# W_in's pooled columns multiplied by w_pool ahead, and the shift row computed by a stationary operand of two columns

### What does this kernel compute?

```python
h = rmsnorm(x, norm1_gain) * (1.0 + scale1) + shift1          # scale1, shift1 from silu(c) @ w_ada + b_ada
proj = h @ w_in                                               # columns: q 512 | k, v 256 | p 512
q, k, v, p = split(proj)
attn_out = sliding_window_attention(q, k, v, ...)             # window 128, 8 query heads, 2 kv heads
# pooling: 4 groups of 128 channels, windows 2, 4, 8, 16
mixed[:, g] = mean of the last w_g rows of p[:, g] - p[:, g]
y = einsum('bsgc,gcd->bsgd', mixed, w_pool)                   # one 128x128 matrix per group
pool_out = y.reshape(B, S, 512) * pool_scale
merged = concat(rmsnorm(attn_out, gain), rmsnorm(pool_out, gain))
x = x + gate1 * (merged @ w_out)
# then h2 = rmsnorm(x) * (1 + scale2) + shift2 and a SwiGLU feed-forward with gate2
```

### What was edited?

1. The pooling acts along tokens and w_pool along channels, so the two commute: W_in's p columns are multiplied by w_pool before the projection (`fold_pool`, plain float32, eight pieces of 128 rows, result in PSUM, split from there into wi_hi and wi_lo). The product needs W_in's p columns transposed; they come in that form from a second input, `wt_p`, laid out on the host. w_pool is loaded early. W_in is split in 16 parts (p and qkv apart), in the order SPLITS. `scale_rows(1)` on ScalarE takes the place of VectorE's `scale_x(1)`.
2. The pooled product per tile (`pool_linear`) goes. ScalarE's copy of it becomes four copies of mix_p, scaled by pool_scale, at the end of the round before. GpSimd's multiplication of w_pool by pool_scale goes. In the middle rounds the transposes of p move ahead of those of q.
3. The shift: the stationary operand is [hi, lo], two columns, against wi_hi, and [hi], one column, against wi_lo. The two rows of the result are copied to SBUF by ScalarE, and a float32 product with ones over those two rows adds them and spreads them over the partitions (`spread_shift`).

```diff
+        SPLITS = (("p", 0), ("p", 1), ("p", 2), ("p", 3), ("qkv", 0), ("p", 4), ("qkv", 1), ("p", 5), ("qkv", 2), ("p", 6),
+                  ("qkv", 3), ("p", 7), ("qkv", 4), ("qkv", 5), ("qkv", 6), ("qkv", 7))
...
+            sp.dma_start(wpl[:, :, :], w_pool[0].rearrange("g c d -> c g d")).then_inc(wt_in[0], 16)
+            for i in range(KT // 2):
+                sp.dma_start(wi_raw[:, 2 * i:2 * i + 2, PC], wt_p[i].rearrange("c j g k -> c j (g k)")
+                             ).then_inc((*wt_in, *wt_xres_in)[i], 16)
             for j in range(KT):
-                sp.dma_start(wi_raw[:, j, :], win_d[j * P:(j + 1) * P, :]).then_inc(piece_in[j], 16)
-            load_xt(1)
+                sp.dma_start(wi_raw[:, j, QKV], win_d[j * P:(j + 1) * P, QKV]).then_inc(piece_in[j], 16)
+                if j == KT // 2:
+                    load_xt(1)
...
-                act.activation(sh_hi[:, ks], mod_col[:, 1, ks].unsqueeze(2).broadcast_to([P, KT // 2, P]), ACT.Copy
-                               ).then_inc(shhi_done, 1)
+                act.activation(sh[:, ks, 0], mod_col[:, 1, ks], ACT.Copy).then_inc(shhi_done, 1)
...
+                if part == "p":
+                    act.wait_ge(wp_ps, j + 1)
+                    act.activation(wi_hi[:, j, PC], bank(wp_bank(j)), ACT.Copy).then_inc(wi_hi_done, 1)
+                else:
+                    act.wait_ge(piece_in[j], 16)
+                    act.activation(wi_hi[:, j, QKV], wi_raw[:, j, QKV], ACT.Copy).then_inc(wi_hi_done, 1)
...
-                act.wait_ge(y_done, t + 1)
+                act.wait_ge(mixp_done, t + 1)
...
-                act.activation(mT[:, NPR:KT, :], bank4(7), ACT.Copy).then_inc(y_evac, 1)
+                for g in range(NP):
+                    last = act.activation(mT[:, NPR + g, :], mix_p[:, g, :], ACT.Copy, scale=vcol[:, PS + g:PS + g + 1])
+                last.then_inc(y_evac, 1)
...
+                dve.wait_ge(wi_hi_done, split(part, j))
+                cols, src = (PC, bank(wp_bank(j))) if part == "p" else (QKV, wi_raw[:, j, QKV])
+                dve.tensor_tensor(wi_lo[:, j, cols], src, wi_hi[:, j, cols].bitcast(F32), ALU.subtract
+                                  ).then_inc(wi_lo_done, 1)
...
-            keep_busy(10)
+            keep_busy(6)
+            def fold_pool(j):
+                wt_landed(pe, j // 2)
...
+                if j >= 5:
+                    pe.wait_ge(wi_lo_done, split("p", j - 5))
+                for g in range(NP):
+                    last = pe.matmul(bank4(wp_bank(j))[:, g, :], wi_raw[:, j, QW + KVW + g * P:QW + KVW + (g + 1) * P],
+                                     wpl[:, g, :], start=True, stop=True)
+                last.then_inc(wp_ps, 1)
             def project_first():
+                for j in range(4):
+                    fold_pool(j)
                 pe.wait_ge(hlo0_first, 1)
...
+                    if part == "p" and k < 4:
+                        fold_pool(k + 4)
...
-                        last = mm3(dst, sh_hi[:, k, :], sh_lo[:, k, :], wi_hi[:, k, cols], wi_lo[:, k, cols],
-                                   k == 0, k == KT - 1)
+                        pe.matmul(dst[0:2, :], sh[:, k, :], wi_hi[:, k, cols], start=k == 0, stop=False, skip_group_check=True)
+                        last = pe.matmul(dst[0:1, :], sh[:, k, 0:1], wi_lo[:, k, cols], start=False, stop=k == KT - 1,
+                                         skip_group_check=True)
+                        if part == 2 and k == 0:
+                            spread_shift(0)
+                        if part == 2 and k == 2:
+                            spread_shift(1)
...
+            def spread_shift(part):
+                dst, src = ((bank(5), shrow_q), (bank(6)[:, 0:KVW], shrow_kv), (bank(7), shrow_p))[part]
+                pe.wait_ge(shrow_done, part + 1)
+                pe.matmul(dst, ones[0:2, :], src[:, :], start=True, stop=True).then_inc(shift_ps, 1)
...
-            def pool_linear(t):
-                pe.wait_ge(mixp_done, t + 1)
-                pe.wait_ge(pT_evac, t + 1)
-                pe.wait_ge(wpl_done, 1)
-                for g in range(NP):
-                    last = pe.matmul(bank4(7)[:, g, :], wpl[:, g, :], mix_p[:, g, :], start=True, stop=True)
-                last.then_inc(y_done, 1)
...
+    w_p = arrays["in_w_in"][0][:, -len(WINDOWS) * P:]
+    arrays["in_wt_p"] = np.ascontiguousarray(w_p.reshape(-1, 2, P, len(WINDOWS), P).transpose(0, 4, 1, 3, 2))
```

More of the change, by code:

```diff
@@ L143, in build_program @@
         ada_in_raw = place("ada_in_raw", [P, KT, D], RAW)
-        sh_hi = place("sh_hi", [P, KT, P], RAW, F32R)
-        sh_lo = place("sh_lo", [P, KT, P], RAW + 4 * KB, F32R)
+        sh = place("sh", [P, KT, 2], RAW, F32R)
+        shrow_q = place("shrow_q", [2, QW], RAW + 4 * KB)
+        shrow_kv = place("shrow_kv", [2, KVW], RAW + 6 * KB)
+        shrow_p = place("shrow_p", [2, PW], RAW + 8 * KB)
         xs = place("xs", [P, 2, KT, P], XIN)
@@ L235, in build_program @@
         KG = QG + 1
-        NV = KG + 1
+        PS = KG + 1
+        NV = PS + NP
         SCALE1, SHIFT1, GATE1, SHIFT2, SCALE2, GATE2 = 1, 0, 2, 3, 4, 5
@@ L248, in build_program @@
         assert sum(FOLDS) == len(BG) * KT
-        PROBS_FIRST = range(1, NT - 2)
+        P_FIRST = range(1, NT - 2)
+        SHIFT_ROWS, SHIFT_SPREAD = (1, 2, 5), (3, 4, 6)
         HALF0 = (0, 1, 3, 5)
@@ L332, in build_program @@
         rel_out = sem("rel_out")
-        bias_in = sem("bias_in")
+        shrow_done = sem("shrow_done")
         bias_done = sem("bias_done")
-        wpl_done = sem("wpl_done")
+        wt_in = [sem(f"wt_in{i}") for i in range(2)]
+        wp_ps = sem("wp_ps")
         dve_chain = sem("dve_chain")
@@ L353, in build_program @@
         mixp_done = sem("mixp_done")
-        y_done, y_evac = sem("y_done"), sem("y_evac")
+        y_evac = sem("y_evac")
         score_done = sem("score_done")
@@ L367, in build_program @@
         rsm_done = sem("rsm_done")
-        xres_in = [sem(f"xres_in{b}") for b in range(2)]
+        wt_xres_in = [sem(f"wt_xres_in{b}") for b in range(2)]
         mhi_done, mlo_done = sem("mhi_done"), sem("mlo_done")
@@ L415, in first_view, with split, wt_landed, wp_bank @@
             return ada_in_raw[:, k, :]
+        PC = slice(QW + KVW, IN)
+        QKV = slice(0, QW + KVW)
+        SPLITS = (("p", 0), ("p", 1), ("p", 2), ("p", 3), ("qkv", 0), ("p", 4), ("qkv", 1), ("p", 5), ("qkv", 2), ("p", 6),
+                  ("qkv", 3), ("p", 7), ("qkv", 4), ("qkv", 5), ("qkv", 6), ("qkv", 7))
+        def split(part, j):
+            return SPLITS.index((part, j)) + 1
+        def wt_landed(eng, i):
+            if i < 2:
+                eng.wait_ge(wt_in[i], 32 if i == 0 else 16)
+            else:
+                eng.wait_ge(wt_xres_in[i - 2], 16)
+        def wp_bank(j):
+            return (5, 6, 7, 0, 1, 5, 6, 7)[j]
         def q_bank(t):
@@ L720, in square_qk, with shift_row, wi_high @@
                                ).then_inc(sqqk_done, 1)
+            def shift_row(part):
+                act.wait_ge(shift_ps, SHIFT_ROWS[part])
+                dst, src = ((shrow_q[:, :], bank(5)[0:2, :]), (shrow_kv[:, :], bank(6)[0:2, 0:KVW]),
+                            (shrow_p[:, :], bank(7)[0:2, :]))[part]
+                act.activation(dst, src, ACT.Copy).then_inc(shrow_done, 1)
             def keep_shift(part):
-                act.wait_ge(shift_ps, part + 1)
+                act.wait_ge(shift_ps, SHIFT_SPREAD[part])
                 dst, src = ((bqkv[:, 0:QW], bank(5)), (bqkv[:, QW:], bank(6)[:, 0:KVW]), (bp[:, :], bank(7)))[part]
                 act.activation(dst, src, ACT.Copy).then_inc(shift_done, 1)
[L727 to L737, removed]
+            def wi_high(part, j):
+                if part == "p":
+                    act.wait_ge(wp_ps, j + 1)
+                    act.activation(wi_hi[:, j, PC], bank(wp_bank(j)), ACT.Copy).then_inc(wi_hi_done, 1)
+                else:
+                    act.wait_ge(piece_in[j], 16)
+                    act.activation(wi_hi[:, j, QKV], wi_raw[:, j, QKV], ACT.Copy).then_inc(wi_hi_done, 1)
+            for n, (part, j) in enumerate(SPLITS):
+                wi_high(part, j)
+                if n == 0:
+                    h_high_first(0, xs0_first, hhi0_first)
+                if n == 2:
+                    h_high_first(1, xs_done, hhi_done)
+                if (part, j) == ("qkv", 5):
+                    scale_rows(1)
             act.wait_ge(rel_done, 1)
@@ L744, in _ @@
                               bass.AP(rel_dram.tensor, h * CHUNK * 3 * CHUNK + CHUNK - 1,
-                                      [[3 * CHUNK - 1, CHUNK], [2 * CHUNK * 3 * CHUNK, NPR], [1, P]])).then_inc(bias_in, 16)
+                                      [[3 * CHUNK - 1, CHUNK], [2 * CHUNK * 3 * CHUNK, NPR], [1, P]])).then_inc(const_in, 16)
             act.dma_start(invc[:, :, :], inv_count.partition_broadcast(P)).then_inc(const_in, 16)
```

(75 more changed lines are left out.)

20 lines of the change are left out of this document (8 added, 12 removed).

### What did one profiled run look like?

How to read it: one execution, slowest core, us unless ns; L and a number is a source line. 1 busy time by engine, 2 the same in 40 slices (tenths; PEclk the granted TensorE clock), 3 DMA queues, 4 the chain that set the end, 5 groups by cost and what they waited for, 6 DMA issues and landing times.

```text
span 949.2 us, 14119 instructions
## 1 busy us (share of the span) xinstructions
PE 925.3 (97%) x4388; PEld 771.2 (81%) x4388; DVE 789.1 (83%) x1203; ACT 522.3 (55%) x1012; POOL 270.5 (29%) x243
## 2 busy tenths in 40 slices
PE   5999999999999999999999999999999999999998
PEld 4887888878887778888888888888888888888886
DVE  7879999987789879797787968878797787978797
ACT  3236867676444747465464645546456463645543
POOL 0024444441100100605125070330705115070334
PEclk9999999999999999999999999999999999999999
DMA  9978454358255594754665455645655655555524
GB/s 353 402 241 284 160 175 137 112 180 276 77 155 177 185 346 139 272 210 179 221 212 187 177 209 196 258 154 190 232 205 192 221 196 202 177 196 202 220 88 178
DMA packets 96135, 193.97 MB, mean 204 GB/s; under 512 B 6512, under 2 KB 57440, under 8 KB 96096
## 3 DMA queue, kind: packets, MB, share of 16 engines
q1 hardware_dynamic: 90720, 182.02, 53.9%
q10 hardware_dynamic: 5376, 11.47, 3.5%
HBM read 176.30 MB, written 17.17 MB: 204 GB/s over the span
## 4 chain that ended last, share of the span: by engine, by line
PE 88%; DVE 4%; ACT 2%; DMA 2%; issue 1%; POOL 1%; ACTq 0%; SPq 0%; DVEq 0%; POOLq 0%
PE ps L2135 28%; PE ps L2137 27%; PE ps L2136 27%; DMA stage<-in_w_ada 1%; PE ps L2358 1%; PE ps L2233 1%; PE ps L2384 1%; DMA sq_m<-in_rel_bias_table 1%; PE ps L2173 1%; PE ps L2244 0%; DMA m_raw<-mixed_scratch 0%; PE ps L2223 0%; DVE acc L1366 0%; ACT s_sb L792 0%; DVE mod_col L1394 0%
## 5 line engine op out<-in xcount | busy, mean ns | idle before, releaser
L1301 POOL TENSOR_TENSOR x<-x,p1s 128x512 f32<-128x512 f32 x80 | 116.0, 1471 | 420.7 <-ACT p1s L998 420.1
L2135 PE MATMUL ps<-bs,ring 128*128 128x512 f32 x344 | 134.0, 390 | 0.8 <-DVE h_lo L1742 0.7
L2137 PE MATMUL ps<-bs,ring 128*128 128x512 f32 x344 | 133.9, 389 | 0.0
L2136 PE MATMUL ps<-bs,ring 128*128 128x512 f32 x344 | 133.9, 389 | 0.0
L1749 DVE TENSOR_TENSOR ring<-s,ring 128x512 fp32r<-128x512 f32 x88 | 69.7, 811 | 49.0 <-ACT ring L919 48.9
L2135 PE MATMUL ps<-h_hi,ring 128*128 128x512 f32 x272 | 106.1, 390 | 0.6 <-DVE h_lo L1742 0.6
L2136 PE MATMUL ps<-h_lo,ring 128*128 128x512 f32 x272 | 105.8, 389 | 0.0
L2137 PE MATMUL ps<-h_hi,ring 128*128 128x512 f32 x272 | 105.8, 389 | 0.0
L919 ACT ACTIVATE ring<-s 128x512 fp32r<-128x512 f32 x88 | 53.8, 623 | 66.5 <-PE ps L2137 66.5
L2135 PEld LDWEIGHTS ps<-bs,ring 128*128 128x128 f32 x344 | 64.6, 188 | 14.9 <-DVE h_lo L1742 1.1
L2136 PEld LDWEIGHTS ps<-bs,ring 128*128 128x128 f32 x344 | 64.6, 188 | 13.4
(11 more groups left out here) (293 smaller groups left out, 2333.7 us busy)
## 6 DMA issues: line engine op xcount, KB each, us to landing
bs<-bs_scratch SPq DMA_DIRECT2D x166, 512.0 KB, 6.1
stage<-in_w_ada SPq DMA_DIRECT2D x24, 512.0 KB, 6.2
raw_g<-in_w_gate SPq DMA_DIRECT2D x11, 1024.0 KB, 5.2
raw_u<-in_w_up SPq DMA_DIRECT2D x11, 1024.0 KB, 7.4
raw_d<-in_w_down SPq DMA_DIRECT2D x20, 512.0 KB, 4.2
ada_in_raw<-in_w_ada SPq DMA_DIRECT2D x16, 512.0 KB, 11.9
wi_raw<-in_w_in SPq DMA_DIRECT2D x8, 640.0 KB, 14.8
wo_raw<-in_w_out SPq DMA_DIRECT2D x8, 512.0 KB, 5.7
```

What stands on the lines that cost most here:

```text
L1301: pool.tensor_tensor(x1_half(t, 1), x1_half(t, 1), p1s[j][:, :], ALU.add).then_inc(pool_evac, 1)
L2135: pe.matmul(dst, s_hi, m_hi, start=start, stop=False, skip_group_check=onto)
L2136: pe.matmul(dst, s_hi, m_lo, start=False, stop=False, skip_group_check=onto)
L2137: return pe.matmul(dst, s_lo, m_hi, start=False, stop=stop, skip_group_check=onto)
```

### What were the times without the change?

| what | before |
|---|---|
| time, median of 3 runs | 950.38 us (949.46 to 950.44) |
| profiled execution: its own time | 951.0 us |
| profiled execution: span | 949.2 us, 14119 instructions |
| TensorE (PE) busy | 925.3 us, 97% |
| VectorE (DVE) busy | 789.1 us, 83% |
| ScalarE (ACT) busy | 522.3 us, 55% |
| GpSimd (POOL) busy | 270.5 us, 29% |
| chain that ended last | PE 88%, DVE 4%, ACT 2%, DMA 2%, issue 1%, POOL 1% |
| HBM | 176.30 MB read, 17.17 MB written, 204 GB/s over the span |

### What was expected?

The prediction took TensorE to bound most attention tiles, with VectorE nearly as full. Its terms, 3.0 + 0.5 - 1.2 = 2.3 us saved plus 0.9 for removed waits, gave 947.2 us, range 944.0 to 950.8.

### Faster or slower?

New time over old: 1.0051, so slower.

The changed kernel is slower. Beside six executions of the kernel before (median 950.41 us, 948.65 to 951.15) it took 955.21 us (953.67 to 956.40), a ratio of 1.0051 with a 95% interval of 1.0039 to 1.0064. Timed again later beside 19 others of the kernel before (951.35 us) it took 954.67 us, ratio 1.0034 (1.0022 to 1.0045). So the change costs 3.3 to 4.8 us where 3.2 us less were forecast.

The account below looks back on a forecast made before the run.

Parts of the forecast that it names:

- 0.9 us for waits removed: In the tiles' rounds: the new order of transposes removes waits, adding 0.9 us to the 2.3 us saved.
- The pooled product's removal: Attention tiles: 0.89 us of TensorE per tile, five on the chain, 4.5 us less 1.5 for VectorE; about 0.5 at the tail.
- the sentence on the other side: The opposing case: VectorE sets the tiles' pace, later start with ScalarE's four copies per tile costs 2.5 us, giving 952.9 us.
- The shift was to save 2.3 us: Shift on TensorE: products fall from 72 to 48, saving 4.6 us; three spreads add about 2.3; net 2.3 us saved.
- TensorE's later end of the first projection: Setup: 32 added products of w_pool and W_in end the first projection 2.3 us later, which the shift gives back.
- half of 7.1 less 1.7: Setup: half of 7.1 us of added products lies in TensorE's idle time; sparing the half clock is worth 1.7 us.
- The setup was to start VectorE's part 1.2 us later: Setup on VectorE: each wi_lo becomes two, so its second w_ada fold and the chain's transfer start about 1.2 us later.
- The half clock at 24 us was to go: Setup: the added products may spare TensorE's half clock of 24 to 26 us, worth 1.7 us.
- The strongest way to the other side: VectorE, already full, sets the tiles' pace, nothing of the products returns, later start with the copies costs 2.5 us: 952.9 us.
- A chance of 0.12 for a slower kernel: Whole kernel: probability 0.12 of slower by over 0.2%, beside 0.60 for faster by over 0.2% and 0.28 within 0.2%.

### Why was the prediction wrong?

**The main cause.** The change took 0.89 us of TensorE's work out of each tile's round, but put four ScalarE copies (1.26 us) of the pooled result ahead of that engine's evacuation of the transposed probabilities. With these copies alone put back beside the evacuations the kernel took 951.38 us instead of 954.67 to 955.21, level with the kernel before (ratio 1.0005, interval 0.9991 to 1.0018). In the new order TensorE waits 1.9 us for this evacuation in round 3, 1.2 us before the change and 0.6 us with the copies put back, and the first scores of that round start 1.5 us later than with the copies put back. VectorE waits for them and for the k,v columns, 1.2 us in all, and, 19.3 of 20 us busy, can't make it up. TensorE, ahead of it from then on, waits again, 2.0 us at 203 us. Behind these waits the granted clock can fall to half: in both profiled executions of the changed kernel behind the second, in one of the two behind the first as well.

The step of the prediction that failed is the one that added 0.9 us for waits removed and had no term for the copies' place in ScalarE's order: TensorE's waits from 60 to 215 us rose from 5.0 to 11.6 us, and the copies' place alone cost 3.3 to 3.8 us. Of these, 1.7 to 1.8 us remain between executions of equal mean granted clock (951.83 for 953.65 us at 0.998; at 1.0, 950.79 in three executions for 952.50 of the changed kernel with its waits filled by idle products); the rest comes with the clock.

Point by point:

- **The pooled product's removal was to bring 3.5 us (4.5 less 1.5 for VectorE, 0.5 at the tail).** The mechanism was right, the size was not. TensorE did gain 0.9 us a round: its lateness went 3.6, 2.7, 1.8, 1.2 us over four rounds. VectorE's stayed at 3.3 to 3.8 us, and the gain ended in waits for it at 186 to 206 us. At full clock, four idle products per tile in the product's place took 954.96 us, sixteen in waits alone 952.50: about 2.5 us were to be had, where the forecast had 3.5. With half of the later w_ada folds left out of VectorE the changed kernel fell to 951.32 us while the one before stayed level (951.63), so VectorE's fullness turns the change's delays into a loss. It is not shown to be all that withheld the gain, since even then the changed kernel was not faster than the one before: its last scores started at 208.60 us behind a wait of 1.5 us for ScalarE's copy of kT, before the change at 208.38. The forecast counted the product on a chain that runs over TensorE; a chain shows what ended last, not how close behind it the next engine runs.
- **The order of ScalarE was left out of the sum.** The copies appear only in the sentence on the other side. They are the largest item, 3.3 to 3.8 us. The sum had nothing for the place of an instruction in an engine that is busy 55% of the time, and the 0.9 us for waits that the new order of transposes was to remove did not come.
- **The shift was to save 2.3 us and so to give back TensorE's later end of the first projection, 2.3 us.** On TensorE it did: the shift's products began 2.6 us later than before (54.49 for 51.88 us) and took 11.1 us instead of 13.8, so that tile 2's began at 65.6 us in both kernels. The forecast's 2.3 us of lateness do not come out of its own terms, half of 7.1 less 1.7, but lie near the 2.6 measured. What failed is the path: VectorE's first evacuation waits for the first part of bqkv, and that was ready at 62.4 us instead of 58.1. 2.6 us of this are the late start, the rest is the detour by way of the rows' product, a copy, the k,v rows, the spread and another copy. With the old shift put back this part of bqkv was ready at 60.6 us, VectorE's q evacuation started 0.2 us earlier, and the kernel took 952.89 us, about 2 us less, with an interval (ratio 1.0013 to 1.0034) that overlaps one of the changed kernel's two (1.0022 to 1.0045). So the shift gave nothing back and probably cost; where that cost arises is open.
- **The setup was to start VectorE's part 1.2 us later.** It was 2.6 us for shift1 and 3.4 us for the first k,v evacuation (66.39 for 63.04). The 1.2 us counted VectorE's own longer work (its sums ended 1.4 us later, so that was about right), but shift1 also needs eight transposes on TensorE, which came 2.6 us later (49.52 for 46.91), behind the folded product and the first projection. The shift could not give this back, as shift1's readiness and the w_ada transfers behind it lie ahead of it. With the transposes and the shift moved forward, and the first k,v evacuation 3.7 us earlier, the kernel took 953.34 us, 1.3 to 1.9 us less; the intervals overlap (ratio 1.0014 to 1.0043 there), so this part is likely and not shown clear of noise.
- **The half clock at 24 us was to go.** It did (0.50 before, 1.00 after), and the 1.7 us set for it fit what the kernel before shows: its executions at a listed 0.998 took 952.08 us, those at 1.0 took 950.49. But 35 of its 79 executions were at 1.0 already and had little to gain there. And the forecast did not ask what the clock would do at the waits that the change would make: it fell there instead. With sixteen idle products in the two largest waits the clock stayed at 1.0 in eight of eleven executions and the time fell by 1.8 us.
- **The strongest way to the other side** was that VectorE sets the pace, and that the later start with the copies costs 2.5 us, at 952.9 us. It had the direction; the clock, the shift's detour and the copies' place are what it lacked. A chance of 0.12 for a slower kernel was low for a change that leaves a second engine, 96% busy, with all of its work.

The Trainium skill, page "TensorE: Matmul & The Clock Gate", section "What's actually happening", says that a gate sets TensorE's clock to 1.2 or 2.4 GHz by how busy the array has been. The traces agree: the granted clock is 1.00 from 200 to 210 us with the waits filled, and without that 0.83 over the same ten microseconds, which hold a wait of 2.0 us and, behind it, the level 0.50.

The Trainium skill, page "Perfetto Trace Analysis", section "Identifying the Most-Contended Engine", warns that the busy share of matmuls is no good measure of how close a kernel is to its limit, because matmuls are pipelined. This case agrees: a product's row gives 0.39 us where the next one starts 0.23 us later. And from 155 to 175 us TensorE is 20.00 of 20 us busy before the change and 19.80 after it, though a product of 0.89 us per tile is gone; how little room VectorE leaves has to be read from its own row, 19.3 of 20 us.

One account does add up, from executions at a listed clock of 1.0: with the product's time put back the change costs 4.5 us (954.96 for 950.49), the product's removal brings 2.5 (952.50), and the clock behind the waits costs 1.8 on the medians, which gives 3.8 us in the measured 3.3 to 4.8. The single causes overlap and must not be added up. The late start, the copies' place, the shift and the clock each gave back 1.3 to 3.8 us alone, more together than the loss: they probably act on the same sequence of VectorE, and a shorter wait also spares the clock. Whether all of them undone together beat the kernel before wasn't tried. Nor was the new order of p's transposes undone alone; it stayed in the run that put the copies back and was level with the kernel before.

### What carries over to other kernels?

Before counting work that leaves an engine, look at the second fullest one in the same rounds: with VectorE at 19.3 of 20 us, 7.1 us taken from TensorE were worth 2.5 at full clock. Where a helper engine gets work in exchange, its place in that engine's order can count more than its length (1.26 us of copies cost 3.3 to 3.8); put it behind whatever the pacing engines wait for. And if TensorE gets waits of about 2 us in exchange for work, look at the granted clock of every execution, not only of the profiled one.

### What did the runs show of the hardware?

- Waits of TensorE of 1.9 and 2.0 us in otherwise full stretches were followed by half clock in some executions and not in others of the same program. The changed kernel's 14 executions list 0.994 to 0.998. Of its two profiled ones, the first shows a single drop, behind the wait at 203 us, though the wait at 104 us was there too; the second shows three, behind the waits at 86 to 90, at 104 to 108 and at 206 to 209 us.
- Drops can shift the whole sequence: in the execution with drops at 90 to 94 and 107 to 110 us the k,v evacuation of tile 3 came at 115.2 us, in the one without at 112.1.
- A product with two stationary columns takes as long as one with 128: the shift's products of 512 columns stood 0.23 us apart in both kernels. Only their number fell.
